# A branch on the row count around the 64-row turns of the next pass in a mixture-of-experts stage

## What was changed

The eight 64-row transposes stand under a branch on the row count of the pass that is being prepared, and that count is loaded into a register first. The transposes are also ordered anew: the four 128-row transposes of the first half of each bank, then the branch with the eight 64-row ones, then the four 128-row transposes of the second half of each bank, which now carry the signal `x_turned`. For pass 0 and for the overflow passes the 64-row transposes are done without a branch.

```diff
-            def turn_x(p):
+            def turn_x(p, rest=None):
 
                 pe.wait_ge(gathered, p * 32 + 32)
+                if isinstance(p, int) and p == 0:
+                    rest = None
+                elif rest is not None:
+                    rest = pe.value_load(over_row[0:1, bass.ds(p * 4 + 3, 1)], min_val=0, max_val=SEQ)
                 for b in range(4):
                     if not (isinstance(p, int) and p == 0):
                         pe.wait_ge(up_drained, p * 8 + b - 3)
-                    for a in range(2):
-                        k = slice((2 * b + a) * P, (2 * b + a + 1) * P)
-                        pe.transpose(bank[b][:, a * PASS:a * PASS + P], gat[0][:, k], ident)
+                    pe.transpose(bank[b][:, 0:P], gat[0][:, 2 * b * P:(2 * b + 1) * P], ident)
+                with (pe.If(rest > P) if rest is not None else nullcontext()):
+                    for b in range(4):
+                        for a in range(2):
+                            k = slice((2 * b + a) * P, (2 * b + a + 1) * P)
+                            pe.transpose(bank[b][:, a * PASS + P:(a + 1) * PASS], gat[1][:, k], ident[0:PB, 0:PB])
                 for b in range(4):
-                    for a in range(2):
-                        k = slice((2 * b + a) * P, (2 * b + a + 1) * P)
-                        ins = pe.transpose(bank[b][:, a * PASS + P:(a + 1) * PASS], gat[1][:, k], ident[0:PB, 0:PB])
-                    ins.then_inc(x_turned, 1)
+                    pe.transpose(bank[b][:, PASS:PASS + P], gat[0][:, (2 * b + 1) * P:(2 * b + 2) * P], ident).then_inc(x_turned, 1)
...
                 for d in range(DN_CH):
                     if d == 1 and ahead:
-                        turn_x(p + 1)
+                        turn_x(p + 1, True)
```

## The program it belongs to

```python
top_vals, top_idx = lax.top_k(logits, TOP_K)          # 4 of 32 experts for each token
gates = jax.nn.softmax(top_vals, axis=-1)
...
def expert_block(args):
    tok, e = args
    xb = h[tok]                                       # the rows routed to expert e
    up = xb @ w_up[e] + b_up[e]                       # 1024 -> 2048
    act = clamped_swiglu(up[:, :D_FF], up[:, D_FF:])
    return act @ w_down[e] + b_down[e]                # 1024 -> 1024
```

## Where the time went without the edit

| | before |
|---|---|
| median of 3 runs | 3010.68 us (3009.47 to 3010.92) |
| profiled execution, own time | 3008.27 us |
| its span in the trace | 3006.5 us |
| TensorE matmul busy over the span | 2776.5 us (92%) |
| TensorE busy in 1400 to 1900, 1900 to 2400, 2400 to 2840 us | 491.44, 500.00, 439.79 us |
| granted clock there, of full speed | 0.99, 1.00, 1.00 |
| mean busy share of the DMA engines there | 0.82, 0.83, 0.84 |
| VectorE busy there | 272.10, 269.21, 247.25 us |

### One profiled run, no edit

How to read it: one execution, slowest core, us unless ns; L and a number is a source line. 1 busy time by engine, 2 the same in 40 slices (tenths; PEclk the granted TensorE clock), 3 DMA queues, 4 the chain that set the end, 5 groups by cost and what they waited for, 6 DMA issues and landing times.

```text
span 3006.5 us, 42801 instructions
## 1 busy us (share of the span) xinstructions
PE 2776.5 (92%) x15843; PEld 2255.4 (75%) x15844; DVE 1254.6 (42%) x2614; ACT 756.5 (25%) x1227; POOL 408.0 (14%) x463
## 2 busy tenths in 40 slices
PE   6988869999999999977999999999999999999970
PEld 4666657777644447757899999999999999999960
DVE  3133323332211112343365465563546556646337
ACT  2101022233300001211233243332323323423221
POOL 1545410000000000230011011111011111101000
PEclk9999978998999999968999999999999999999995
DMA  5201110000001103145698798896878889978627
GB/s 152 76 22 36 28 29 15 0 14 14 14 28 42 42 29 127 43 178 209 222 343 303 255 322 317 297 329 242 281 276 308 296 289 332 335 276 309 226 70 297
DMA packets 248217, 527.90 MB, mean 176 GB/s; under 512 B 29585, under 2 KB 61841, under 8 KB 248146
## 3 DMA queue, kind: packets, MB, share of 16 engines
q1 hardware_dynamic: 207888, 462.01, 43.4%
q0 software_dynamic: 21504, 55.37, 5.6%
q10 hardware_dynamic: 18754, 9.52, 1.4%
HBM read 492.60 MB, written 42.63 MB: 178 GB/s over the span
## 4 chain that ended last, share of the span: by engine, by line
PE 89%; DVE 3%; issue 3%; DMA 2%; ACT 1%; ACTq 1%; POOL 1%; SPq 0%; POOLq 0%; DVEq 0%
PE bank L1224 33%; PE bank L1904 11%; PE bank L1858 4%; PE bank L1254 4%; PE bank L1255 4%; PE bank L1256 4%; PE bank L1143 4%; PE bank L1763 3%; PE bank L1847 3%; PE bank L1727 2%; PE bank L1246 2%; PE bank L1781 2%; PE bank L1880 2%; PE bank L1247 2%; PE bank L1882 2%
## 5 line engine op out<-in xcount | busy, mean ns | idle before, releaser
L1224 PE MATMUL bank<-arena,ring 128*128 128x128 f32 (+2 forms) x4096 | 520.0, 289 | 13.4 <-issue 13.4
L1224 PEld LDWEIGHTS bank<-arena,ring 128*128 128x128 f32 x4096 | 518.4, 193 | 16.8 <-issue 14.4
L1224 PE MATMUL bank<-arena 128*128 128x128 f32 (+2 forms) x4096 | 512.7, 287 | 0.0
L1224 PEld LDWEIGHTS bank<-arena 128*128 128x128 f32 x4096 | 509.7, 191 | 0.0
L1029 DVE TENSOR_SCALAR arena<-bank,arena 128x192 f32<-128x192 f32 x512 | 189.3, 411 | 366.4 <-PE bank L1224 365.3
L1904 PE MATMUL bank<-arena,ring 128*128 128x512 f32 x768 | 331.7, 595 | 0.8 <-issue 0.8
L1015 DVE TENSOR_TENSOR lo_arena<-arena,w_hi 128x2048 fp32r<-128x2048 f32 x128 | 292.0, 2281 | 0.0
L1904 PEld LDWEIGHTS bank<-arena,ring 128*128 128x128 f32 x768 | 146.6, 191 | 185.5 <-issue 185.5
L861 ACT ACTIVATE w_hi<-arena 128x2048 fp32r<-128x2048 f32 x128 | 242.6, 1895 | 0.0
L806 POOL DMA_INDIRECT y_rows_dram<-arena x64 | 62.5, 976 | 1126.0 <-ACT arena L893 1019.1
L1254 PE MATMUL bank<-w_hi,act_hl 128*128 128x512 f32 x512 | 203.7, 398 | 0.0
(11 more groups left out here) (331 smaller groups left out, 3462.9 us busy)
## 6 DMA issues: line engine op xcount, KB each, us to landing
ring<-in_w_up_dram SPq DMA_DIRECT2D x128, 1024.0 KB, 6.9
arena<-in_w_up_dram SPq DMA_DIRECT2D x128, 1024.0 KB, 6.8
arena<-in_w_down_dram SPq DMA_DIRECT2D x128, 1024.0 KB, 5.1
arena<-y_rows_dram SPq DMA_DIRECT2D x8, 2048.0 KB, 17.0
ring<-in_w_in_dram SPq DMA_DIRECT2D x15, 1024.0 KB, 5.5
arena<-in_x_dram SPq DMA_DIRECT2D x16, 512.0 KB, 9.1
ring<-in_w_ssm_glu_dram SPq DMA_DIRECT2D x8, 512.0 KB, 4.2
ring<-in_w_attn_o_dram SPq DMA_DIRECT2D x4, 1024.0 KB, 5.3
```

Source lines behind the costliest of these rows:

```text
L1224: ins = pe.matmul(bank[u % 4][:, a * PASS:a * PASS + rows], up_chunk(2 * m + k // 4)[:, k % 4, f:f + P], x_T[:, k, 0:rows], start=(k == 0) ...
```

## Expected

The prediction took TensorE to bound the expert stage. Its terms, 3010.7 - 11.7 (skipped turns) + 2.5 (load and branch) + 1 (change of form), gave about 3002; it predicted 3002.5 us, range 2997 to 3011.

## Measured

The edit saved 0.7% of the run time.

| | before | changed |
|---|---|---|
| median, same session | 3010.80 us (3006.22 to 3013.25, 6 runs) | 2989.41 us (2982.09 to 2995.82, 6 runs) |
| ratio to before | | 0.993 (95% interval 0.9914 to 0.9947) |
| profiled execution, own time | 3008.27 us | 2995.82 us |
| its span in the trace | 3006.5 us | 2994.1 us |
| first up matmul of the experts to the last down matmul | 1549.5 us | 1532.4 us |

Its profiled execution is the slowest of its six, so the two traces are only 12.4 us apart; 4.6 us of that pair run the other way ahead of the experts, where nothing was changed. The expert stage itself is 17.1 us shorter.

What follows compares the result with a forecast made beforehand.

Steps and rivals of the forecast that it cites:

- TensorE is the bound in the expert stage: Expert stage, 1400 to 2840 us: TensorE busy 1431 of 1440 us, so a microsecond taken out should come off the end.
- 18 or 19 passes skip: Expert passes: 18 or 19 have a next pass of at most 128 rows and leave out the eight 64-row turns.
- 0.63 us for the eight small turns: First 64-row turn to the instruction behind them: 0.63 us saved per skipping pass, about 11.7 us less in all.
- 2 to 3 us for load and branch that the short turns can't cover: Middle of the turns, 31 times: register load and branch expose 0.05 to 0.1 us of issue a pass.
- The strongest way to the other side: Amid the turns: load and branch not hidden, 0.6 us a pass, 18.6 us in all, about 3019 us; slower given 0.14.
- 1 us for a second change of form in the passes that keep the turns: Thirteen passes keeping small turns: one more change between 128-row and 64-row turns, about 0.1 us each, 1 us in all.

## Afterwards

### Why the prediction was wrong: the term of the turns was too small, two costs did not come, and code placement was missing

The main cause of the outcome is the one that was forecast, the eight 64-row turns that 18 passes leave out; they brought about 15 of the 21.4 us (18 passes at 0.83 us, 41.30 us a pass before and 40.47 after). With branch, load and order unchanged and only the condition set so that all turns are kept, the kernel took 3004.55 us, against 2988.47 for the changed one on the same chip: 16.1 us for the skipping. A second part, about 5 us in the traces, is the start of the last pass, where TensorE idles beside packets on the instruction queue, and now for a shorter time.

- **TensorE is the bound in the expert stage: right.** What a pass lost on TensorE came off the end of that stage, with 1 to 2 us lost elsewhere. In the 22nd pass the turns wait 1.31 us for the gathered rows (0.21 before); most of that is no price of the skipping, as it was 0.83 us with the new order alone and 1.03 us with load and branch but every turn kept. In the 14th, 0.6 us go to idle time of "issue", which every kernel with the added register load shows there (0.4 to 0.8 us) and the kernels without it don't.
- **18 or 19 passes skip: right**, 18. The passes with more than 128 rows are 14 and not 13: the group of 208 down matmuls was read up to 2870 us, ahead of the last pass's down product, and the changed kernel's group over the whole stage has 224, at 16 a pass.
- **0.63 us for the eight small turns: too small.** It was taken from the start of the first to the start of the matmul behind them. The time that a stretch costs is that of the whole stretch with and without: 1.60 us for sixteen turns against 0.79 for eight, and 0.83 us from pass to pass. The step from a 128-row to a 64-row turn costs about 0.09 us more (four 128-row turns take 0.44 us to the next of their kind and 0.53 to one of 64 rows) and goes with them. The down product starts 0.35 us after the start of four 128-row turns, where the next of their kind would start after 0.44, which is another 0.09. This was 3.3 us of the miss (15.0 instead of 11.7).
- **2 to 3 us for load and branch that the short turns can't cover: missed.** The distances around both are those without them: 0.23 us from the last down matmul to the first turn in all passes but the 14th and the 22nd, 0.44 us for the four turns with the branch behind them. The exception tells something: in the program the load stands behind the wait for the gathered rows, and in the 14th pass these rows come just in time (the first turn is 0.13 us late in the kernel before). There the kernels with the load lose another 0.4 to 0.8 us. That TensorE has then run dry and the load shows is the likely reason, not a tested one. The strongest way to the other side, 0.6 us a pass and 3019 us, rested on the same step and falls with it. The 0.13 us a turn, too, was a duration shared out (1.03 us for eight overlapping turns); the starts are 0.11 us apart. The Trainium skill, "Advanced Engine Details and Errata", section "Control Flow Timing", gives about 108 ns for a compare-and-branch; no stretch here shows it: the turns on the two sides of a skipped branch start 0.11 us apart, like any two others.
- **1 us for a second change of form in the passes that keep the turns: missed.** With the new order alone, those stretches took 1.58 us instead of 1.60 and the kernel 3009.31 us, ratio 1.0003 (0.9991 to 1.0016).
- **Left out altogether: the place of the code.** By the program's listing the change makes the loop's code six instructions longer. The last pass is a copy of its own behind the loop; its first up matmul waited 6.82 us before and 2.60 after, and the stretch from the turns for it to its end went from 79.8 to 74.9 us. With all turns kept under the branch it waited 2.69 us, with only the order new, where the code does not move, 6.75 us. Four idle transposes ahead of the loop in the kernel before, with no load and no branch, changed the wait to 4.48 us and brought 0.3% (ratio 0.9971, 0.9953 to 0.9990). So it is placement, and luck: the same change with some 250 instructions in front, of which all but a load and a branch are never executed, took 3179.48 to 3263.18 us, and its last pass had 6.08 us of gaps and took 79.1 us again.

The terms as measured: 3010.8 - 15.0 (turns) - 5.0 (last pass) + 1.7 (14th and 22nd pass) = 2992.5 us, 3 us above the median of 2989.4; that rest lies within the spread of 7 to 11 us that the second pass brings to the traces, by whether its code is fetched again, and it was not followed further. The miss of 13.1 us (3002.5 predicted) is then 3.3 us of turns, 3.5 us of costs that did not come and 5.0 us of placement, less 1.7 us, and this rest.

The Trainium skill, "Runtime: NRT & Kernel Launch", section "Instruction fetch mechanics", says that code is refilled in 16 KB blocks and that a taken branch whose target isn't within the window makes the engine wait for a fetch. The traces agree: packets of 16 KB, two or three at the start of the last pass, where the branches over the other widths of the up product are taken. The section counts 256 instructions to a block, calls the prefetch purely sequential and puts the window at two blocks. Here the measurement decides otherwise: the kernel before goes from 1500 to 2840 us through a loop of about 1,020 TensorE instructions (by the program's listing) with taken branches, without one packet on that queue. It also gives TensorE room for 2,048 instructions, with which this agrees; but room alone is not all, as the same loop behind 250 more instructions had 95 fetches in 1000 us.

### What to carry to other kernels

Cost work that is to be taken out of a pipelined engine by the stretch around it, from the instruction before to the instruction behind, since the changes of form at its edges go too. A register load and a branch in TensorE's stream cost nothing in 29 of 31 passes here, even between turns of 0.11 us; where the engine had just waited for its rows, 0.4 to 0.8 us once seem to be theirs. Where a loop on one engine is long, look at the instruction queue before and after every change, in the steady rounds, in the second round and behind the loop: a change of some instructions in length moved the time by 0.3% here, and 250 instructions by 5.6% or more against the kernel before, while the saved work was 0.5%. The run to hold against it is the same program with the constant of the branch changed, not the kernel before.

### What the runs showed of the hardware that was not expected

- The same loop's code is fetched again while it runs, or isn't, with its place: no fetch in 1340 us with the one placement (1500 to 2840 us of the kernel before), 95 in 1000 us with the code about 250 instructions further on, and 3179.48 to 3263.18 us against 3009.91 for the kernel before in that session. Even there the first five passes had none of the cost.
- In five of seven traces the loop's code was fetched a second time in its second round, with about 3.5 to 4 us of idle time and a granted clock of 0.69 to 0.89 over the 11 us from 1434 us on: 62.3 to 65.6 us for that pass instead of 54.8. Most of the run-to-run spread probably comes from there.
- A gap can cost more than its length: after the 6.82 us gap the granted clock was 0.89 over the next 19.5 us, after the 2.60 us gap 0.91 over 19.0 us, about 2 us more each (an estimate, 0.11 x 19.5 and 0.09 x 19.0). It need not: with all turns kept under the branch the gap was 2.69 us, the clock stayed at 1.00 (2.4 GHz) over the next 19.0 us, and the last pass took 73.4 us from its turns to its end instead of 74.9.
- Among their own kind, 64-row turns start 0.06 us apart and 128-row turns 0.11 us (single records of the kernel before). The change of form at the edges comes on top: eight 64-row turns took 0.63 us up to the next matmul, and leaving them out saved 0.81 us.
